# Attention slots by tile kind, four row buffers for the third tile's norm, mask cast on ScalarE, conv rows issued by SyncE

**Profile.** One profiled execution on the slowest core, in us unless ns is written; L12 is line 12 of the kernel. 1 busy time (PEld: TensorE's weight loads), 2 busy tenths in 40 slices (PEclk: granted clock), 3 DMA queues, 4 the chain that ended last, 5 costly groups with the idle time before them and its releaser, 6 DMA issues.

```text
span 5305.2 us, 80528 instructions; the slowest of 8 cores (5291.2 to 5305.2 us)
## 1 busy us (share of the span) xinstructions
PE 5155.3 (97%) x27280; PEld 2433.9 (46%) x27280; DVE 2609.3 (49%) x4452; ACT 2012.2 (38%) x4248; POOL 508.1 (10%) x815
## 2 busy tenths in 40 slices
PE   4897999999999999999999999999999999999999
PEld 2443444444444444444444444444444444444444
DVE  4543544645545455544545545455544555445443
ACT  3532433434334343433434334343333433434321
POOL 3111100101010010100101010000100101010000
PEclk7998999999999999999999999999999999999999
DMA  9899985866658566675766657566675666657544
GB/s 212 190 241 189 230 227 165 217 186 191 209 168 235 165 198 194 193 221 161 215 189 198 206 164 227 160 199 205 186 219 167 209 196 193 207 170 217 168 134 139
DMA packets 546370, 1028.70 MB, mean 194 GB/s; under 512 B 399665, under 2 KB 400049, under 8 KB 455858
## 3 DMA queue, kind: packets, MB, share of 16 engines
q1 hardware_dynamic: 515298, 970.06, 60.6%
q0 software_dynamic: 30672, 53.50, 6.7%
HBM read 888.17 MB, written 83.89 MB: 183 GB/s over the span
## 4 chain that ended last, share of the span: by engine, by line
PE 92%; DMA 4%; DVE 2%; issue 1%; ACT 1%; POOL 1%; SPq 0%; DVEq 0%; ACTq 0%; POOLq 0%
PE psum L536 44%; PE psum L551 22%; PE psum L560 8%; PE psum L601 8%; PE psum L764 4%; PE psum L730 2%; DMA ringF<-wsrc 1%; PE psum L684 1%; DMA hnTM<-arena 1%; PE psum L712 1%; ACT catB L837 1%; PE psum L634 1%; DMA arena<-hnTM 0%; POOL ringF L1314 0%; DMA wscr<-ringM 0%
## 5 line engine op out<-in xcount | busy, mean ns | idle before, releaser
L536 PE MATMUL psum<-hnTF,ringF 128*128 128x512 bf16 x11264 | 2575.3, 380 | 28.5 <-DVE th L1045 28.5
L536 PEld LDWEIGHTS psum<-hnTF,ringF 128*128 128x128 bf16 x11264 | 1082.3, 98 | 1303.0 <-issue 64.4
L551 PE MATMUL psum<-ringF,actb 128*128 128x512 bf16 x5632 | 1254.9, 379 | 1.8 <-DMA ringF<-wsrc 1.8
L551 PEld LDWEIGHTS psum<-ringF,actb 128*128 128x128 bf16 x5632 | 549.3, 98 | 662.7 <-issue 4.9
L837 ACT ACTIVATE th<-psum 128x512 f32<-128x512 f32 x704 | 419.0, 595 | 931.2 <-PE psum L536 929.6
L1045 DVE SCALAR_TENSOR_TENSOR th<-th,psum 128x512 f32<-128x512 f32 x704 | 481.4, 684 | 456.4 <-ACT th L837 455.8
L1037 DVE TENSOR_TENSOR actb<-psum,th 128x512 bf16<-128x512 f32 x704 | 487.0, 692 | 413.1 <-PE psum L536 356.9
L560 PE MATMUL psum<-hnTM,ringM 128*128 128x512 bf16 x2144 | 507.2, 380 | 2.9 <-DVE hnTM L1037 2.9
L1037 DVE TENSOR_TENSOR h<-psum,h 128x512 f32<-128x512 f32 x256 | 176.9, 691 | 648.6 <-PE psum L601 648.6
L837 ACT ACTIVATE arena<-h 128x512 bf16<-128x512 f32 (+1 forms) x316 | 224.5, 710 | 498.4 <-DVE h L1037 485.6
L1306 POOL TENSOR_TENSOR stat<-stat,col_mh 128x1 f32<-128x1 f32 x320 | 198.5, 631 | 2145.6 <-DVE stat L1045 2008.2
(11 more groups left out here) (123 smaller groups left out, 3354.9 us busy)
## 6 DMA issues: line engine op xcount, KB each, us to landing
ringF<-wscr SPq DMA_DIRECT2D x455, 1024.0 KB, 6.2
ringM<-wscr SPq DMA_DIRECT2D x210, 1024.0 KB, 6.6
ringF<-wscr SPq DMA_DIRECT2D x60, 768.0 KB, 5.2
h<-x SPq DMA_DIRECT2D x64, 512.0 KB, 10.5
out<-h SPq DMA_DIRECT2D x64, 512.0 KB, 7.9
wscr<-ringF SPq DMA_DIRECT2D x29, 1024.0 KB, 14.0
ringF<-wsrc POOLq DMA_DIRECT2D x25, 1024.0 KB, 18.8
ringM<-wscr SPq DMA_DIRECT2D x30, 512.0 KB, 6.0
```

The costliest lines, as they stand in the source:

```text
L536: i = e.matmul(bank4(s % 4), lhsT=wt[:, k, c0:c0 + 128], rhs=hnT_F[:, :, k, :], start=k == 0, stop=k == KD - 1)
L551: i = e.matmul(bank(b), lhsT=actb[:, f, b * 128:(b + 1) * 128], rhs=wt[:, f - lo, :], start=f == 0, stop=f == NF - 1)
```

**Old kernel.**

- time, median of 3 runs: 5316.23 us (5312.49 to 5800.3)
- profiled execution: 5306.75 us, span 5305.2 us
- TensorE / VectorE / ScalarE / GpSimd busy: 97% / 49% / 38% / 10%
- TensorE busy, 80 to 100 us: 1.34 of 20 us, granted clock 0.50
- TensorE busy, 330 to 490 us: 130.97 of 160 us, granted clock 0.90
- TensorE busy, 4900 to 5060 us: 160.00 of 160 us, granted clock 1.00
- 36 conv matmuls in later stages: 2.17 us

**Reference program.**

```python
for i in range(DEPTH):                     # 2 layers, x: (32, 2048, 1024) float32
    hn = rms_norm(h, mix_norm[i])
    if i % 2 == 0:                         # layer 0, "A"
        z = hn @ a_w_in + a_b_in           # q 512 | k 128 | v 128 | GLU input 1024
        attn = sliding_window_attention(q, k, v, a_sinks)   # window 128, blocks of 128
        conv = conformer_conv(c, ...)      # GLU, causal depthwise conv of 31, LayerNorm, silu
        h = h + concatenate([attn, conv]) @ a_w_out
    else:                                  # layer 1, "C"
        z = hn @ c_w_in
        pool = multiscale_pool(z[..., :512], ...)
        sgu = chunked_spatial_gating(z[..., 512:], ...)
        h = h + concatenate([pool, sgu]) @ c_w_out
    h = h + swiglu(rms_norm(h, ffn_norm[i]), w_gate[i], w_up[i], w_down[i])   # D_FF 2816
return rms_norm(h, final_norm)
```

**Modification.** The kinds of slots for probabilities (A_PN), their transposes on TensorE (A_PT) and the values (A_V) are now three: for the first tile, for the other tiles whose transposes TensorE does, and for the rest. Four row buffers serve the norm of mixer A from the third tile on. The mask cast moves from VectorE to ScalarE. SyncE issues the conv rows of every tile, and so far did it for the first alone. Conv slabs are built some slots earlier, and in the first stage SyncE's loads of the second tile and write-backs change places. At the end each finish follows a variance at once.

```diff
-A_PN = tuple(s + 3 for s in A_S)
-A_V = tuple(s + 8 for s in A_S)
-A_PT = (14,) + tuple(s + 1 for s in A_V[:7])
+A_PN = (tuple(s + 5 for s in A_S), tuple(s + 3 for s in A_S), tuple(s + 3 for s in A_S))
+A_PT = (tuple(s + 6 for s in A_S), tuple(s + 7 for s in A_S), ())
+A_V = (tuple(s + 7 for s in A_S), tuple(s + 9 for s in A_S), tuple(s + 8 for s in A_S))
-A_CT = 42
+A_CT = (44, 44, 42)
...
-CVB_AT = {0: (0, 1, 2, 3), 2: (4, 5, 6, 7), 4: (8, 9, 10, 11), 7: (12, 13, 14, 15), 11: (16, 17)}
-CVB_KEEP = (3, 5, 8, 11, 13)
+CVB_AT = {0: (0, 1, 2, 3), 2: (4, 5, 6, 7), 4: (8, 9, 10, 11), 5: (12, 13, 14, 15), 7: (16, 17)}
+CVB_KEEP = (3, 5, 8, 15, 16)
...
+    kind = lambda m: 0 if m == 0 else 1 if pe_turns(m) else 2
...
+        rowP = [view(pp1, i * 2 * KB, 1024, BF) for i in range(2)]
...
-        nrow = lambda m, b: (rowA1[b] if m == 1 else row4[2 + b % 2] if mix[m][0] == "A" and m > 1 else row4[b])
+        nrow = lambda m, b: (rowA1[b] if m == 1 else (row4[2 + b] if b < 2 else rowP[b - 2]) if mix[m][0] == "A" and m > 1 else
+                             row4[b])
...
                     w.wait_ge(a_sq, 4 * t + 4)
-                    if m > 1 and b >= 2:
-                        w.wait_ge(d_tM[b - 2], 16 * n_tM(m))
...
                 if kd == "C" and t + 2 < nt and b >= 2:
-                    w.wait_ge(d_tM[b], 16 * n_tM(m + 1))
+                    w.wait_ge(d_tM[b - 2], 16 * n_tM(m + 1))
...
+                    w.wait_ge(d_cst, 16)
+                    act(mask2[:], cst0[:, K_MASK:K_MASK + 512].rearrange("p (a s) -> p a s", s=256), AF.Copy).then_inc(
+                        k_mask, 1)
...
                     stt(rstd(stg, b), ss(stg, 1, b), EPS, ss(stg, 0, b), ALU.add, ALU.add).then_inc(f_var, 1)
+                    if p == NP_ - 1 and b > 0:
+                        finish(p, b - 1)
...
-                if s == A_SH and m > 0:
-                    shuffles(e, w, t)
...
             def mix_a(m, t, s):
-                if m == 0 and s == A_SH:
+                if s == A_SH:
                     shuffles(e, w, t)
...
-                        if s == 3 and nt > 1:
+                        if s == 15 and nt > 1:
                             load_x(1)
-                        if s == 9:
+                        if s == 4:
                             keep_M(2)
```

More of the change, by code:

```diff
@@ L351, in build @@
         d_sh0 = sem("d_sh0")
+        k_mask = sem("k_mask")
         d_out = [sem("d_out%d" % i) for i in range(NB)]
@@ L650, in mix_a @@
                     conv(m, t, A_CV.index(s))
[L651 to L656, removed]
+                if s in A_V[kind(m)]:
+                    values(m, t, A_V[kind(m)].index(s))
+                if s in A_PT[kind(m)]:
+                    turn_p(t, A_PT[kind(m)].index(s))
+                if pe_turns(m) and 0 <= s - A_CT[kind(m)] < 2:
+                    turn_conv(t, s - A_CT[kind(m)])
                 if A_OUT <= s < A_OUT + 8:
@@ L942, in mix_a @@
                     act(so[:, 12:16], so[:, 8:12], AF.Exp).then_inc(a_exp, 1)
-                if s in A_PN:
-                    p = A_PN.index(s)
+                if s in A_PN[kind(m)]:
+                    p = A_PN[kind(m)].index(s)
                     w.wait_ge(a_pn, 8 * t + p + 1)
@@ L949, in mix_a @@
                     j.then_inc(a_pa, 1)
-                if s in A_V:
-                    p = A_V.index(s)
+                if s in A_V[kind(m)]:
+                    p = A_V[kind(m)].index(s)
                     b, gp = divmod(p, 2)
@@ L955, in mix_a @@
                         AF.Copy).then_inc(ea_o, 1)
-                if pe_turns(m) and s in A_PT:
-                    p = A_PT.index(s)
+                if s in A_PT[kind(m)]:
+                    p = A_PT[kind(m)].index(s)
                     w.wait_ge(a_t, 8 * t + p + 1)
@@ L963, in mix_a @@
                 if pe_turns(m):
-                    if s in (A_CT, A_CT + 1):
+                    hf = s - A_CT[kind(m)]
+                    if 0 <= hf < 2:
                         w.wait_ge(a_pa, 8 * t + 8)
-                        w.wait_ge(a_lt, 2 * t + s - A_CT + 1)
+                        w.wait_ge(a_lt, 2 * t + hf + 1)
                         v = bankb(B_CV).rearrange("p (c q n) -> p c q n", q=NPH, n=128)
                         for c in range(2):
-                            silu(t, 2 * (s - A_CT) + c, v[:, c, :, :])
+                            silu(t, 2 * hf + c, v[:, c, :, :])
                 elif s in A_CAT:
@@ L1058, in constants @@
                 i.then_inc(k_vec, 1)
[L1060 to L1063, removed]
             def ffn_slot(p, s):
@@ L1144, in softmax_max @@
                 if p == 0:
-                    w.wait_ge(k_vec, 3)
+                    w.wait_ge(k_mask, 1)
                 if p == 0 and m > 0:
@@ L1201, in mix_a @@
                         gain_m(0, b)
-                    masks()
                 if A_GLU <= s < A_GLU + 8 and (s - A_GLU) % 2 == 1:
@@ L1213, in mix_a @@
                        bvb[:].unsqueeze(1).broadcast_to([128, NB, 128]), ALU.add).then_inc(ea_v, 1)
-                if s in A_PN:
-                    softmax_norm(m, t, A_PN.index(s))
+                if s in A_PN[kind(m)]:
+                    softmax_norm(m, t, A_PN[kind(m)].index(s))
                 if s in A_S:
@@ L1297, in vector @@
                     ffn_tail(p)
-            for b in range(NB):
-                finish(NP_ - 1, b)
+            finish(NP_ - 1, NB - 1)
         def gpsimd(e):
@@ L1479, in mix_a @@
             def mix_a(m, t, s):
-                if m == 0 and s == A_SH:
+                if s == A_SH:
                     shuffles(e, w, t)
                 if not pe_turns(m):
-                    if s in A_PN:
-                        p = A_PN.index(s)
+                    if s in A_PN[2]:
+                        p = A_PN[2].index(s)
                         w.wait_ge(a_pa, 8 * t + p + 1)
@@ L1490, in mix_a @@
                                               in_=Pn[p % 2].rearrange("p v g s -> p (v g s)")).then_inc(d_tP[p % 2], 16)
-                    if s == A_CT:
+                    if s == A_CT[2]:
                         w.wait_ge(a_ln, 4 * t + 4)
```

**Outcome.** Run time went up by 1.2%.

The changed kernel takes 5382.49 us (median), where the kernel before took 5316.70 us beside it: the ratio is 1.0125, interval 1.0111 to 1.0139. It is slower by 1.25%, and the time lies above the range of the prediction (5275 to 5375 us). The profiled executions differ by 74 us, 5379.0 against 5305.2 us of span. In some executions the cores of one die or of both were granted a lower clock and ran longer, and all times told here are those of the other executions.

The account below looks back on a forecast made before the run. TensorE, busy for 97% of the span, was taken to set the end. The terms summed as 5316 - 30 - 22 + 75 = 5339 us; the prediction was 5338 us, range 5275 to 5375.

Parts of the forecast that it names:

- the loss from the conv rows: From the fourth tile on, SyncE's second probability transpose stands behind the rows: 5.8 us in each of 13 tiles, 75 us.
- early gains: Gains in TensorE's early idle stretches: 30 us at the third tile's norm and 22 us in the first stage.
- 22 us won in the first stage: First stage: conv rows start some 15 us sooner and earlier softmax maxima shorten each attention step, 22 us together.
- 30 us from the four row buffers: Third tile's norm: TensorE's 28.5 us idle goes, with about 2.5 us at half clock behind it, 30 us.
- The tail: End of the kernel: forecast, together with the masks, to give about nothing.

**Why the prediction was wrong, and where it was right.**

The prediction was 5338 us; the changed kernel took 5382.5 us. It priced the loss from the conv rows about right (75 us, against 78.5 measured) and counted 52 us of early gains against it, of which the traces show 9: the first stage lost 5.3 us where 22 were to be won, and the row buffers gave 14.6 us, not 30.

**The main cause of the outcome: the conv rows on SyncE. Forecast right.** It was said that from the fourth tile on the second probability transpose would stand behind 16 row copies in SyncE's queue, that TensorE would wait 4.6 us for it and lose 1.2 us more at a lower clock, 75 us in 13 tiles. The changed kernel shows 13 waits, 57.9 us in all, 4.4 to 5.1 us each, and the 28 feed-forward stages that hold these tiles grew from 4455.9 to 4534.4 us: 78.5 us, 6.0 a tile. Two runs close it from both sides: the changed kernel with GpSimd issuing the rows took 5301.5 us and 4456.6 us in those stages; the kernel before with only the rows moved to SyncE took 5383.8 us and 4531.0 us. What those stages lost is more than the whole loss of 66 us (5316.7 to 5382.5 us).

**What it is about the queue.** The transpose has room, and the block must fit into it. In the fourth tile of the kernel before it was issued 2.6 us after the rows began, landed 4.2 us later, and its matmuls came 1.9 us after that (1.7 to 3.1 us over the 13 tiles). In the changed kernel it landed in 3.1 us, where the forecast had 3.7, so it could have gone out some 6 us after the first row without a wait. The 16 copies take SyncE 10.3 us to issue, 0.60 us each, and the wait was 4.4 us. With 8 of the copies on GpSimd the block was 5.15 us, the wait was gone, and the stages took 4449.5 us. With all 16 behind that transpose, not ahead of it, they still took 4515.9 us: the conv matmuls waited for the rows, and the next transpose, issued as early as before but right behind a held-back slab load, took 5.8 to 8.8 us to land, not 3.1. The rows themselves landed sooner from SyncE in the changed kernel (median 1.9 us) than from GpSimd in the kernel before (4.2 us), but issuing took longer (0.60 against 0.55 us), and the choice that looked better for one copy was worse for the queue. The Trainium skill, "DMA: Bandwidth & Descriptors", section "Issuing engine by pattern", calls the path of SyncE generally faster and gives plain copies and transposes to it. By the landing of the rows in these two kernels the traces agree, by the time of issue they do not, and with eight copies on each engine SyncE's landed in 2.9 us (median) and GpSimd's in 2.4 us; the measurements decide. The Trainium skill, "Trainium Kernel Development and Optimization", section "Key Constraints", says that issuing from several engines only saves the sequencers' issue time. The traces agree: the split took SyncE's block from 10.3 to 5.15 us, and in this slot that was enough.

**Step that failed: 22 us won in the first stage.** The prediction reasoned that maxima taken under the exponentials of the step before would shorten each attention step, and that the rows would start some 15 us sooner. The rows did: SyncE began them at 70.0 us, not 87.0. But the step grew: it took 7.2 to 7.6 us in the kernel before and takes 9.7 to 10.9 us now (7.3 the last). And the maximum does not run under exponentials at all: the exponentials of one step end at 70.6 us, and the next maximum starts at 74.5 us. What the prediction left out is ScalarE's order. With the probabilities two slots later, the exponentials of step p+1 come between the probabilities of step p and the copy of its transpose out of PSUM; that copy must be done before the values and the next scores, and the next scores before the next maximum. So maximum, normalization, exponentials and copy stand in one row, and TensorE waits 3.8 to 5.7 us for the probabilities in each of the eight steps, 42.1 us in all, where seven such waits took 19.0 us. The first tile took 5.3 us longer, not 22 less. With the old slots for the first tile alone, and the rest of the change kept, it took 152.3 us where the changed kernel takes 173.5 and the kernel before 168.2: the early rows, with the other early shifts, are worth 16 us, which is TensorE's wait for the rows (15.7 to 19.5 us by core before, 1.1 us at most with the old slots), and the new slots cost 21. The forecast had put the rows and the shorter steps into one sum of 22 us; its part on the rows held, its part on the steps had the wrong sign.

**Term that was mis-sized: 30 us from the four row buffers.** The wait of 28.5 us did vanish, and the mechanism was as told: in the kernel before ScalarE stood 26.50 us before the third row, waiting for a transpose, with the tanh behind it.

```profile
471.89 1.15 ACT L837 ACTIVATE arena<-h,stat 128x1024 bf16<-128x1024 f32 x1 [26.50 <-DMA hnTM<-arena]
```

But the stage became only 14.6 us shorter (182.5 to 167.9). The wait had been counted from the slowest core alone (21.4 to 28.5 us over the cores), and what was hidden under it was not asked: the four transposes take SyncE 40 to 50 us in this stretch, where the mean busy share of the DMA engines is 1.05 (366 to 544 us; 0.97 from 354 to 537 us in the kernel before), and the slab loads that stand behind them go out at 486 to 502 us, at 487 in the kernel before. While TensorE idled, they landed in time; now it arrives first and waits for slabs, 5.4 to 21.3 us by core. The medians of the cores nearly add up: 24.4 us of the old wait went, 9.4 us of slab waits came, and the stage is 14.6 us shorter. With the row buffers alone in the kernel before, the stage took 167.8 us, so the give-back needs no other part of the change; in the other kernels with the four buffers it took 160.4 to 168.1 us. Whether SyncE's order or the load on the DMA engines sets the landing was not tried apart; every trace shows the two together.

**Left out of the sum.** The second tile's stretch grew by 6.9 us: the 16 issues took 20.4 us there on the slowest core, and TensorE waited 5.6 to 11.6 us for the rows by core. With GpSimd issuing them (8.7 us) it took 185.9 us, as before (185.5). Yet the kernel before with only the rows moved did not show it (185.6 us; 11.5 to 16.6 us of issue, and no wait on five of the eight cores), so it takes the shifted early work too, and which part stays open. The tail gave nothing, as forecast: with GpSimd issuing the rows the last stretch took 127.3 us, 127.0 before. It took 124.4 us with the rows on SyncE, for a reason that stays open. The mask cast was not tried alone.

**Sum.** Forecast -30, -22 and +75 (+23 us); the traces give -14.6, +5.3, +6.9, -1.3 (the stretch beside the third tile's A), +78.5 and -2.6 (+72.2 us; the slowest cores of the two profiles differ by 74 us, the timed medians by 66 us).

**What to carry to other kernels.**

Before work is moved to a queue that is "free", write down what it issues in the slots behind, and how long after the block's start each of these can still go out without a wait. A block that ends by then costs nothing, and one that does not costs at least its excess in every tile (room of 6 us: 8 copies in 5.15 us cost nothing, 16 copies in 10.3 us cost 6 us a tile). When an in-order engine's wait is taken away, ask what else became ready only because of it. When pipelining deeper, list the order on every engine of the loop: here the copy that frees a buffer for the next step must not stand behind the long operation of that next step.

**What the runs showed that was not expected.**

- Splitting the 16 copies between two issuers gave the fastest kernel tried, 0.9958 of the kernel before. Its 28 later stages (4449.5 us) are even under those with all copies on GpSimd (4456.6 us), where TensorE still waits for the rows, 2.9 to 5.3 us by core; in the split kernel it does not, in these stages.
- A short wait in a dense stretch costs more than itself: each of about 4.4 us lengthened its tile by 6.0 us. Over the 28 stages TensorE's waits grew by 54 us (medians of the cores, 9.3 to 63.6 us), the stages by 78.5 us. The values matmuls right behind it took 0.64 us where the same four took 0.41 us in the same tile's first step, and the stretches around the wait (us; busy time of TensorE, its weight loads, VectorE, ScalarE, GpSimd; granted clock, DMA share, GB/s) show 0.50, the level of 1.2 GHz, right after 4.4 us without a matmul:

```profile
935.00:940.00 5.00, 0.67 (x6) 0.11 (x4) 4.30 (x8) 1.43 (x4) 0.00 (x0) 0.88 0.39 79
940.00:944.00 4.00, 3.95 (x12) 1.40 (x13) 0.62 (x3) 0.38 (x1) 0.00 (x0) 0.50 0.85 259
```

- The length of the third tile's norm stage varies from core to core by up to 22 us in one execution (156.4 to 178.0 us with the rows on GpSimd), although all cores run the same program: with the stall gone the stage depends on when slabs land. TensorE waited for slabs 0.0 us on the core of 156.4 us and 20.4 us on that of 178.0 us. In the kernel before the cores lay within 8 us (179.0 to 186.6 us).
